# Attention outputs accumulated with tokens on partitions, norms issued in pieces, output product tile by tile: one trunk layer on eight cores

## The diff under test

The values now carry, per head, 64 columns, one column of ones and one of padding. The exponentials become the stationary operand, so that an output has 128 tokens on partitions and 65 columns per head, its last the sum. `att_scale` takes the reciprocal of that one column per head and multiplies each head by it into SBUF; `att_turn` multiplies the result with an identity on TensorE, which puts channels back on partitions, and copies it out, one step later. Two banks take turns, and the pools of the projections (d2) and of the gates (d3) have one bank fewer. The norm of a tile is emitted in pieces between the products of the feed-forward phase, of the first projection and of the output product. The output product goes tile by tile, with all its weights held at once, and part of the pooling of half 1 is woven into that of half 0.

```diff
-        def norm_gen(nidx, tile, part="ab", sq="pa", sc="v", mo="a", mid=None, stat=None):
+        def norm_gen(nidx, tile, part="ab", sq="pa", sc="v", mo="a", mid=None, stat=None, gap=0):
...
+            for _ in range(gap):
+                yield 1
...
-        def ff_phase(which, nidx, tiles, after_block=None, tile_done_a=None, tile_done_b=None, norm_done=(),
-                     lazy_load=None, blk0_hook=None, defer_last=False, chunk_done=None, first_mod=None):
+        def ff_phase(which, nidx, tiles, after_block=None, tile_done=None, side=(), lazy_load=None,
+                     blk0_hook=None, chunk_done=None, first_mod=None):
             ig = nidx * 3 + 2
             ntt = len(tiles)
+            side = list(side)
+
+            def pump(k):
...
+                while k > 0 and side:
+                    try:
+                        next(side[0][1])
+                        k -= 1
+                    except StopIteration:
+                        side.pop(0)
...
+                last = bi == nb - 1
                 if not first:
...
+                    while side and side[0][0] <= step and not last:
+                        pump(1)
                     if step < ntt:
                         ff_GU(G, U, rg, ru, nj, tiles[step], step % 2, jjs=[0])
...
+                    for m in range(8):
+                        if m == 4 and step < ntt:
+                            ff_GU(G, U, rg, ru, nj, tiles[step], step % 2, jjs=range(1, nj))
+                            pump(2)
...
+                        if step >= 1:
+                            ff_DN(Dn, rd, nj, tiles[step - 1], (step - 1) % 2, ig, ms=[m],
+                                  chunk_done=chunk_done if last else None)
+                            pump(2)
...
+                    if step >= 1 and last and tile_done is not None:
+                        side.append((step - 1, tile_done(step - 1)))
...
-        VB = (mem(oX[3], 12288, BF16, "p (i h f) -> p i h f", i=8, h=4),
-              mem(oX[1], 15360, BF16, "p (i h f) -> p i h f", i=10, h=4))
+        VB = (mem(oX[3], 8448, BF16, "p (i h f) -> p i h f", i=8, h=4),
+              mem(oX[1], 10560, BF16, "p (i h f) -> p i h f", i=10, h=4))
         KCT = mem(oX[3] + 12288, 4096, BF16, "p (h t) -> p h t", h=4)
-        VC = mem(oX[0] + 10240, 6144, BF16, "p (i h f) -> p i h f", i=4, h=4)
-        RC = mem(oX[1] + 15360, 1024, F32)
+        VC = mem(oX[0] + 10240, 4224, BF16, "p (i h f) -> p i h f", i=4, h=4)
+        RC = mem(oX[1] + 10560, 32, F32, "p (s c) -> p s c", s=2)
+        ON = mem(oX[1] + 10592, 1024, BF16, "p (s t) -> p s t", s=2)
...
-        RSQ = mem(oG + 2048, 4096, F32, "p (s t) -> p s t", s=2)
-        KNF = mem(oG + 6144, 8192, F32, "p (s t) -> p s t", s=4)
-        VST = mem(oG + 14336, 4096, F32, "p (s t) -> p s t", s=2)
-        PRC = mem(oG + 18432, 4096, BF16, "p (s h t) -> p s h t", s=2, h=2)
+        RSQ = mem(oG + 2048, 6144, F32, "p (s t) -> p s t", s=3)
+        KNF = mem(oG + 8192, 8192, F32, "p (s t) -> p s t", s=4)
+        VST = mem(oG + 16384, 8192, F32, "p (s t) -> p s t", s=4)
+        PRC = mem(oG + 24576, 4096, BF16, "p (s h t) -> p s h t", s=2, h=2)
...
-                    actv(dst, bank_ap(b).rearrange("p (h t d) -> p h t d", h=4, t=2), AF.Copy, [banks[b]], [rv])
+                    vcopy(dst, bank_ap(b).rearrange("p (h t d) -> p h t d", h=4, t=2), [banks[b]], [rv])
                 else:
-                    sv = i % 2
+                    sv = i % 4
...
-        def att_norm(half, hp, c0, acc):
-            rc = P.R("rc")
-            ra = rqt(half, hp, c0, 256)
+        def att_scale(acc, nq, s):
             ab = bank_ap(acc)
-            vrecip(RC[0:64, :], ab[64:128, 0:256], [banks[acc]], [rc])
-            vrecip(RC[64:128, :], ab[0:64, 256:512], [banks[acc]], [rc])
-            vtt(QT[half][0:64, hp, c0:c0 + 256], ab[0:64, 0:256], RC[0:64, :], ALU.mult, [banks[acc], rc], ra)
-            vtt(QT[half][64:128, hp, c0:c0 + 256], ab[64:128, 256:512], RC[64:128, :], ALU.mult, [banks[acc], rc], ra)
+            rc, ro = P.R("rc", s), P.R("on", s)
+            vrecip(RC[:, s, 0:2 * nq], ab[:, 0:132 * nq].rearrange("p (x e) -> p x e", e=66)[:, :, 64], [banks[acc]], [rc])
+            for x in range(2 * nq):
+                vts(ON[:, s, x * 64:(x + 1) * 64], ab[:, x * 66:x * 66 + 64], RC[:, s, x:x + 1], ALU.mult,
+                    [banks[acc], rc], [ro])
+
+        def att_turn(half, hp, c0, acc, nq, s):
+            ab = bank_ap(acc)[:, 264:264 + 128 * nq] if nq == 1 else bank_ap(acc)[:, 0:256]
+            for x in range(nq):
+                mm(ab[:, x * 128:(x + 1) * 128], ON[:, s, x * 128:(x + 1) * 128], IDENT, x == 0, True,
+                   [P.R("on", s), r_ident], [banks[acc]], inc=(x == nq - 1), sgc=True)
+            vcopy(QT[half][:, hp, c0:c0 + 128 * nq], ab, [banks[acc]], rqt(half, hp, c0, 128 * nq))
 
         def ctx_att():
-            P.claim(oG + 18432, 4096, [("prc", s) for s in range(2)])
-            prev = None
+            P.claim(oG + 24576, 4096, [("prc", s) for s in range(2)])
+            done = []
             n = 0
 
             def pv(item):
                 hp, sq, s = item
-                acc = 2
-                for kt in range(2):
-                    for h in range(2):
-                        mm(bank_ap(acc)[:, h * 256:(h + 1) * 256], VB[0][:, 2 * sq + kt, hp, h * 64:h * 64 + 128],
-                           PRC[:, s, h, kt * 256:(kt + 1) * 256], kt == 0 and h == 0, kt == 1,
-                           [P.R("vb", 0, 2 * sq + kt), P.R("prc", s)], [banks[acc]], inc=(kt == 1 and h == 1), sgc=True)
-                att_norm(0, hp, sq * 256, acc)
+                acc = 2 + s
+                ab = bank_ap(acc)
+                for qt in range(2):
+                    for kt in range(2):
+                        for h in range(2):
+                            x = 2 * qt + h
+                            mm(ab[:, x * 66:x * 66 + 65], PRC[:, s, h, kt * 256 + qt * 128:kt * 256 + qt * 128 + 128],
...
+                               VB[0][:, 2 * sq + kt, hp, h * 66:h * 66 + 65], x == 0 and kt == 0, kt == 1,
+                               [P.R("vb", 0, 2 * sq + kt), P.R("prc", s)], [banks[acc]],
+                               inc=(kt == 1 and x == 3), sgc=True)
+                att_scale(acc, 2, s)
+
+            def turn(item):
+                hp, sq, s = item
+                att_turn(0, hp, sq * 256, 2 + s, 2, s)
...
+                    if len(done) > 1:
+                        turn(done[-2])
                     yield 1
-                    if prev is not None:
-                        pv(prev)
-                    prev = (hp, sq, s)
+                    if done:
+                        pv(done[-1])
+                    done.append((hp, sq, s))
...
-                acc = 4
-                par = b % 2
+                acc = 4 + s
+                ab = bank_ap(acc)
                 for k in range(4 * g, min(4 * g + 4, nk)):
                     Vs, vt, rv = kl[k][3:6]
                     for h in range(2):
-                        c = h * 256 + par * 128
-                        mm(bank_ap(acc)[:, c:c + 128], Vs[:, vt, hp, h * 64:h * 64 + 128],
-                           PRW[:, s, h, k * 128:(k + 1) * 128], par == 0 and k == 0 and h == 0, k == nk - 1,
+                        mm(ab[:, h * 66:h * 66 + 65], PRW[:, s, h, k * 128:(k + 1) * 128],
+                           Vs[:, vt, hp, h * 66:h * 66 + 65], k == 0 and h == 0, k == nk - 1,
                            [P.R("prw", s, g), rv], [banks[acc]], inc=(k == nk - 1 and h == 1), sgc=True)
-                if par == 1 and 4 * g + 4 >= nk:
-                    att_norm(1, hp, (b - 1) * 128, acc)
+                if 4 * g + 4 >= nk:
+                    att_scale(acc, 1, s)
+
+            def turn(item):
+                hp, b, kl, s = item
+                att_turn(1, hp, b * 128, 4 + s, 1, s)
...
+                        if g == 1 and len(done) > 1:
+                            turn(done[-2])
+                        if done:
+                            pv(done[-1], g)
...
+            us = [wacq(("wo", half, mu)) for mu in range(4)]
+            for ti, (t0, n, cond) in enumerate(OWN[half]):
+                for m in range(8):
+                    uo = us[m // 2]
+                    cs = slice((m % 2) * 128, (m % 2) * 128 + 128)
+                    b = dpool.next()
+                    for j in range(8):
+                        mm(bank_ap(b), uo[1][:, j, cs], MRG[half][j][:, ti * 512:(ti + 1) * 512],
+                           j == 0, j == 7, [uo[2], P.R("mrg", half, j)], [banks[b]], inc=(j == 7))
+                    vstt(xview(m, t0, 512), bank_ap(b), DER[:, 5, m, cond:cond + 1], xview(m, t0, 512),
+                         ALU.mult, ALU.add, [banks[b], r_der[5]], [rx(m, t0)])
+                    yield 1.75
+            for uo in us:
...
-        def mixer(q_hooks):
+        def mixer(left):
+            while left and left[0][0] <= 2:
```

(108 more changed lines are left out.)

29 lines of the change are left out of this document (11 added, 18 removed).

## What the kernel has to compute

```python
def trunk_layer(x, mod, lp, k_ctx=None, v_ctx=None):
    h = modulate(rms_norm(x, lp['g_ff1']), sh1, sc1)
    x = x + 0.5 * g1 * swiglu(h, lp['w_ff1_in'], lp['w_ff1_out'])
    h = modulate(rms_norm(x, lp['g_mix']), sh2, sc2)
    proj = h @ lp['w_in']                       # p | q | k | v | gates
    q = rms_norm(q, lp['q_gain'])               # per head, 8 heads of 64
    k = rms_norm(k, lp['k_gain'])
    a = pool_mixer(p, lp['w_pool'], lp['pool_scale']) @ lp['w_br_pool']
    if k_ctx is None:
        att = context_attention(q, k, v)        # dense, 256 tokens per request
    else:                                       # 8x16 neighbourhood + bias, and 512 cached keys
        att = latent_attention(q, k, v, k_ctx, v_ctx, lp['rpb'])
    b = att @ lp['w_br_att']
    x = x + g2 * ((gates[:, :, 0] * a + gates[:, :, 1] * b) @ lp['w_out'])
    h = modulate(rms_norm(x, lp['g_ff2']), sh3, sc3)
    x = x + 0.5 * g3 * swiglu(h, lp['w_ff2_in'], lp['w_ff2_out'])
```

## Where the time went without the edit

| | before |
|---|---|
| time, median of 3 (lowest to highest) | 1849.54 us (1849.36 to 1862.58) |
| the profiled execution: its time, its span | 1857.48 us, 1855.5 us |
| busy: TensorE, VectorE, ScalarE, GpSimd | 85%, 57%, 27%, 8% of the span |
| mean granted clock of TensorE, eight cores | 0.928 to 0.938 |

### Its profile

How to read it: one execution, slowest core, us unless ns; L and a number is a source line. 1 busy time by engine, 2 the same in 40 slices (tenths; PEclk the granted TensorE clock), 3 DMA queues, 4 the chain that set the end, 5 groups by cost and what they waited for, 6 DMA issues and landing times.

```text
span 1855.5 us, 24855 instructions; the slowest of 8 cores (1838.7 to 1855.5 us)
## 1 busy us (share of the span) xinstructions
PE 1568.2 (85%) x8420; PEld 714.9 (39%) x8420; DVE 1051.1 (57%) x1560; ACT 501.3 (27%) x749; POOL 142.5 (8%) x220
## 2 busy tenths in 40 slices
PE   2689999999999858676576767589988999999998
PEld 1234444444444323232233333234433444444443
DVE  2466556555665564487645454645546666666665
ACT  2541111111101368363344344114342111111111
POOL 1320000000000120000000000011010000000000
PEclk8799999999999988899778888889999999999999
DMA  9804443443232334512123241444412221112204
GB/s 190 201 12 74 66 69 69 69 69 65 43 54 46 97 135 86 144 23 67 37 78 79 67 111 29 137 108 96 82 33 35 35 34 35 35 35 43 38 1 182
DMA packets 35642, 134.87 MB, mean 73 GB/s; under 512 B 4928, under 2 KB 5056, under 8 KB 33472
## 3 DMA queue, kind: packets, MB, share of 16 engines
q0 software_dynamic: 22416, 80.09, 25.5%
q1 hardware_dynamic: 13104, 53.18, 8.1%
HBM read 192.38 MB, written 20.97 MB: 115 GB/s over the span
## 4 chain that ended last, share of the span: by engine, by line
PE 71%; DVE 14%; issue 5%; ACT 5%; DMA 4%; DVEq 0%; POOL 0%; ACTq 0%; SPq 0%; POOLq 0%
PE ps L393 67%; DVE arena L425 6%; DVE arena L406 5%; ACT arena L402 4%; PE ps L390 4%; DVE arena L410 4%; DMA arena<-wts 2%; DMA nv<-arena 1%; DMA arena<-xin 1%; ACT L402 1%; DMA nkT<-arena 0%; DVEq L183 0%; POOL arena L577 0%; POOL arena L305 0%; DVE arena L422 0%
## 5 line engine op out<-in xcount | busy, mean ns | idle before, releaser
L393 PE MATMUL ps<-arena 128*128 128x512 bf16 (+2 forms) x7108 | 1485.4, 365 | 176.5 <-DVE arena L410 83.0
L393 PEld LDWEIGHTS ps<-arena 128*128 128x128 bf16 x7108 | 651.6, 100 | 967.6 <-issue 356.1
L410 DVE SCALAR_TENSOR_TENSOR arena<-ps,arena 128x512 f32<-128x512 f32 (+2 forms) x860 | 561.2, 715 | 74.3 <-PE ps L393 38.5
L402 ACT ACTIVATE arena<-ps 128x512 f32<-128x512 f32 (+4 forms) x428 | 271.3, 651 | 1134.3 <-PE ps L393 542.0
L406 DVE TENSOR_TENSOR arena<-arena,ps 128x512 bf16<-128x512 f32 (+1 forms) x198 | 130.2, 657 | 398.4 <-PE ps L393 372.4
L406 DVE TENSOR_TENSOR arena<-arena 128x512 f32<-128x512 f32 (+10 forms) x210 | 149.7, 727 | 156.4 <-ACT arena L402 130.0
L305 POOL DMA_DIRECT2D arena<-wts x150 | 80.0, 536 | 1482.7 <-PE ps L393 1152.1
L390 PE MATMUL ps<-arena 64*128 64x128 bf16 (+3 forms) x1312 | 103.4, 243 | 105.5 <-DVE arena L406 101.7
L402 ACT ACTIVATE arena<-arena 128x512 bf16<-128x512 f32 (+6 forms) x230 | 165.6, 748 | 94.9 <-DVE arena L410 37.1
L390 PEld LDWEIGHTS ps<-arena 64*128 64x128 bf16 (+1 forms) x1312 | 66.1, 103 | 167.2 <-issue 157.6
L425 DVE RECIPROCAL arena<-ps 64x256 f32<-64x256 f32 x64 | 112.3, 1755 | 11.3 <-PE ps L390 6.7
(11 more groups left out here) (10 smaller groups left out, 6.4 us busy)
## 6 DMA issues: line engine op xcount, KB each, us to landing
arena<-wts POOLq DMA_DIRECT2D x150, 512.0 KB, 7.2
arena<-xin SPq DMA_DIRECT2D x8, 1024.0 KB, 13.2
xspill<-arena SPq DMA_DIRECT2D x4, 2048.0 KB, 6.5
arena<-xspill SPq DMA_DIRECT2D x4, 2048.0 KB, 9.6
yoT<-arena SPq DMA_DIRECT2D x32, 256.0 KB, 2.2
arena<-ebias SPq DMA_DIRECT2D x12, 640.0 KB, 4.0
arena<-ebias SPq DMA_DIRECT2D x8, 768.0 KB, 4.2
nkT<-arena SPq DMA_DIRECT2D x8, 256.0 KB, 5.5
```

The source lines that it names most:

```text
L393: return P.emit("pe", lambda e: e.matmul(out, lhsT=lhsT, rhs=rhs, start=start, stop=stop), reads=reads, writes=writes, inc=inc)
L402: return P.emit("act", lambda e: e.activation(out=out, in_=in_, func=func, **kw), reads=reads, writes=writes)
L410: return P.emit("dve", lambda e: e.scalar_tensor_tensor(out=out, in0=in0, scalar=scalar, in1=in1, op0=op0, op1=op1), reads=reads, writes=w ...
```

## Timing with the edit

New time over old: 0.9292, so faster.

The kernel now takes 1721.07 us (median of 4, 1720.27 to 1722.74) against 1849.45 us before: a ratio of 0.9292, 95% interval 0.9250 to 0.9335, or 128 us less.

A forecast was written before the change was run, and what follows sets the result against it. TensorE was taken to set the pace almost everywhere, held up in the attention by waits for VectorE's reciprocals. 1849.5 - 85 (waits) - 10 (clock) - 15 (seams) + 15 (gates' pool) = 1754.5 us; predicted 1755 us, 1722 to 1795.

The forecast's parts named there:

- The waits, 85 of 101.7 us to come back: Attention: TensorE idles 101.7 us ahead of latent and context products until VectorE's reciprocals free one PSUM bank; 85 us come back.
- the new, short operations off the path: Attention: the new short VectorE operations, estimated at 65 us in all, delay nothing, since a bank has a whole step to come free.
- The clock, "I count 10 us": Attention slices: a busier TensorE should be granted a higher clock than 0.7 and 0.8, saving 10 us.
- the products, "I call it even": Attention matmuls: 65 columns streamed for 128 or 256, but weights still loaded and turning products added; no net change.
- The gates' narrower pool, plus 15 us: Gates' pool cut from three banks to two: their product already waits 27.3 us for VectorE; 15 us added.
- The seams, 15 us to be hidden: Three short stretches where TensorE idles 22 us: norms in pieces and the output product by tiles hide 15 us.

## Review

### Why the prediction was right in direction and too small

The prediction was 1755 us, 1722 to 1795; measured were 1721.07 us, a gain of 128 us instead of 95, just under the low end. Faster was right, and so was the mechanism. On core 1, the same core in both traces, the stretch with both attentions fell from 434.0 to 312.7 us, and all else together moved by 0.2 us.

**The main cause** of the gain is the length of VectorE's reciprocals over 64x256 elements. With the old layout (outputs with channels on partitions) and one bank kept and only these cut to 4 columns (the rest of the division was left out), that stretch took 336.1 us instead of 429.8, and the kernel 1745 us instead of 1842: some 92 us. The second bank adds some 26 us (336.1 to 310.2 us). Together they are as much as the whole gain of the change. The new layout is the way by which a reciprocal needs to be taken of one column per head only. By itself it brought nothing more, since the old layout with short reciprocals and two banks was as fast (1718 us): TensorE is busy for 261.9 us of the stretch in the new layout and for 270.6 us in that old one, but idles 50.8 us against 39.6. In the new layout the banks may weigh more: on one bank its stretch took 391.6 us, but there the turning products were moved too, so that the bank's share is not known.

**The waits, 85 of 101.7 us to come back: right in kind, and near the mark by some luck.** The wait of the attention's products for VectorE fell from 99.7 to 27.0 us on core 1, 72.7 us and not 85. The prediction had put the new, short operations off the path; the 27.0 us stand ahead of the turning products, which wait for the new multiplications. TensorE's idle time in the stretch fell from 125.8 to 50.8 us, 75.0 us, near the forecast of 85 - 15 = 70, because the 12 us too many here and the 11 us too many for the pool of the gates (below) cancel; 6 us less of waits for ScalarE were not forecast. The reasons given were one bank and long operations. With two banks and the long reciprocals the wait ahead of the attention's products did fall by 63 us (103.4 to 40.6), but 33 us came back ahead of other products, whose evictions queue behind the reciprocals on VectorE.

**The clock, "I count 10 us", and the products, "I call it even": the step that failed, a term mis-sized.** The prediction expected a higher clock from a busier TensorE and put 10 us on it, and nothing on the products of the new layout. TensorE's own busy time in the stretch fell by 46.3 us (308.2 to 261.9). The 128x512 products there are the same ones, and went from 220.8 to 197.8 us while the mean granted clock rose from 0.84 to 0.92. What a wait does to such products stands in the timeline of the kernel before, core 1:

```profile
848.11 1.90 PE L393 MATMUL ps<-arena 128*128 128x512 bf16 x8
851.11 0.60 PE L390 MATMUL ps<-arena 128*128 128x256 bf16 x4 [1.10 <-DVE arena L406]
856.81 1.01 PE L390 MATMUL ps<-arena 128*128 128x256 bf16 x4 [5.10 <-DVE arena L406]
857.61 3.62 PE L393 MATMUL ps<-arena 128*128 128x512 bf16 x8
```

Eight products take 1.90 us ahead of a wait of 5.10 us for the attention's multiplications, and eight of the same shape 3.62 us behind it, where the granted clock is 0.50 (857.6 to 861.0 us) instead of 1.00 (847.4 to 850.8 us). The mean granted clock of the stretch tells how much of it ran at which of the two. By it the products would take 220.8 x 0.84 / 0.92 = 202 us in the changed kernel; 197.8 were measured. Over all eight kernels their busy time times the mean granted clock stayed between 182 and 187 us:

| kernel | TensorE idle in the stretch | granted clock | busy, 128x512 | busy x clock |
|---|---|---|---|---|
| before | 125.8 us | 0.84 | 220.8 us | 185 |
| old attention in the changed kernel | 126.1 us | 0.85 | 216.4 us | 184 |
| new attention, one bank | 103.7 us | 0.88 | 212.8 us | 187 |
| old attention, two banks | 105.4 us | 0.88 | 211.4 us | 186 |
| old, one bank, short reciprocals | 55.8 us | 0.92 | 203.3 us | 187 |
| changed kernel | 50.8 us | 0.92 | 197.8 us | 182 |
| new attention alone | 49.9 us | 0.93 | 195.9 us | 182 |
| old, two banks, short reciprocals | 39.6 us | 0.94 | 195.1 us | 183 |

The products with the values and the turn went from 68.3 to 53.7 us; the old ones at a clock of 0.94 took 59.8 us (old layout, two banks, short reciprocals), so that more than half of this, too, came with the clock, and some 6 us with the narrower products that had been called even. The saved wait thus paid twice, once as idle time and once as a faster engine: about 30 us where 10 were counted. (The groups overlap in part, so that their differences do not add up to the 46.3 us.) The prediction had the slices' clock of 0.7 and 0.8 before it and put no busy time against it. The Trainium skill, page "TensorE: Matmul & The Clock Gate", section "What's actually happening", says that the throttled state is the default and that activity releases it. The eight rows agree: from about 126 to 40 us of idle time the mean clock rises from 0.84 to 0.94.

**The gates' narrower pool, plus 15 us: hardly there.** The prediction had read the 27.3 us of idle time ahead of the 128x512 products as want of banks for the gates. It was not that. In the timeline of the kernel before, core 7, on which it was read, these 27.3 us are six waits, all ahead of the pooling's products and all ended by the VectorE operation that makes their operand, 128x1024 elements that do not come from PSUM:

```profile
924.31 1.22 DVE L410 SCALAR_TENSOR_TENSOR arena<-arena 128x1024 bf16<-128x1024 f32 x1
...
925.68 1.01 PE L393 MATMUL ps<-arena 128*128 128x512 bf16 x2 [6.39 <-DVE arena L410]
```

A bank more or less does not touch them. On core 1 this wait was 17.7 us and is 21.3 us in the changed kernel, of which 21.1 are the same pooling products. With the old layout, two banks and short reciprocals the narrower pools show in 3 us of waits ahead of the latent projections; only with the long reciprocals do they show in more.

**The seams, 15 us to be hidden: next to nothing came of them.** The prediction had 22 us of idle time at three places where one phase follows another, and wanted norms in pieces and the output product by tiles to hide 15. With these edits alone the kernel gained 0.7% (ratio 0.9929, 0.9894 to 0.9963); with the attention alone the ratio was 0.9321 against 0.9292 for all, and the intervals overlap. On core 1 the output product by tiles took 8.2 us off its stretch and the last norms 3.6 us off theirs, but the pieces of norm made the seam before the first new keys 8.3 us longer (42.6 to 50.9 us); with the new attention and the old norms it took 42.5 us. In that seam GpSimd's busy time went from 5.5 to 15.2 us, of which 6.6 us are the two of each norm's eight multiplications that now go there, and the granted clock fell from 0.86 to 0.77; which of the two edits of the norm, the pieces or GpSimd's share, costs the time was not tried apart.

Put together on core 1: idle time forecast 85 - 15 = 70 us less, measured 75.0; busy time forecast 10 us less, measured 46.3; seams forecast 15 us less, measured 0.2. That is 121.5 us where the sum had 95; the clock and the products make 36 us of the difference of 26.5, the idle time 5, and the seams take 15 back.

### What to carry to other kernels

Where TensorE waits for VectorE, look at the length of the operation at the head of the wait before giving it another buffer: a second bank hides it from one waiter, but here the evictions that stood behind it on the same engine still waited, and 33 us of wait moved to other products. Before reading a wait as want of a buffer, look in the timeline for what the operation that ended it makes: a free bank, or the operand. Divide where the divisor is narrow. And where a stretch shows a low granted clock together with idle time, put a price on the clock from the busy time of products that the change does not touch: busy time times the ratio of the clocks. The new clock has to be forecast as well; in these eight kernels it was 0.84 with 29% of the stretch idle, 0.92 with 16% and 0.94 with 13%.

### What the runs showed of the hardware

VectorE's reciprocal from PSUM took 1755 ns for 64x256 elements and 180 ns for 64x4: (1755 - 180) / 252 = 6.3 ns for each further column. An operation of two multiplications (SCALAR_TENSOR_TENSOR, also f32 from PSUM) took 748 ns for 128x512 and 479 ns for 128x256 elements in the stretch with the attentions of the changed kernel, 1.05 ns a column, so that a column of reciprocal costs six of those.

The Trainium skill, page "VectorE: DVE Perf Modes", section "First, the fixed hardware budget", says that a reciprocal runs as an iterated division in hardware with a repeat count of 8. It gives no time for it, and no run here shows the repeats; what the rows show is the factor of 6 a column.

The number of partitions did not show in it: a reciprocal of 128x4 took 171 ns in the changed kernel, one of 64x4 took 180 ns. That is why the layout matters for the division: with tokens on partitions 128 tokens are divided in one column per head, with channels on partitions the same divisor stood 64 times in the bank.
